# The second half of the first key weights, issued from ScalarE's DMA queue

### Which function is being tuned?

```python
def rmsnorm(x, g):
    xf = x.astype(jnp.float32)
    y = xf * lax.rsqrt(jnp.mean(xf * xf, axis=-1, keepdims=True) + EPS)
    return (y * g.astype(jnp.float32)).astype(x.dtype)
...
def mlstm_mixer(xn, state, w_in, b_gate, g_out, w_out):
    B, S, _ = xn.shape
    p = (xn @ w_in).astype(jnp.float32)
    q, k, v, o, gi, gf = jnp.split(
        p, [QK_W, 2 * QK_W, 2 * QK_W + V_W, 2 * QK_W + 2 * V_W, 2 * QK_W + 2 * V_W + H_A], axis=-1)
...
def trunk(x, C0, n0, m0, g_mix, g_ffn, g_final, a_w_in, ...):
    for i in range(DEPTH):
        xn = rmsnorm(x, g_mix[i])
...
        x = x + y.astype(x.dtype)
        x = x + swiglu(rmsnorm(x, g_ffn[i]), f_w_gu[i], f_w_down[i]).astype(x.dtype)
```

### What does the change do?

The load of the second piece of the first key weights leaves SyncE's list, where it stood between the first quarter of the chunk and the second quarter of the own frames. ScalarE's queue issues it right behind the norm weights. Size, destination and semaphore are the same.

```diff
@@ -439,7 +439,6 @@
                 if q == 0:
                     sync.dma_start(raw[:, 1, 0:2 * HALF], w_keys[0][:, 0:2 * HALF]).then_inc(loaded[1], 16)
                     first_chunk(0)
-                    sync.dma_start(raw[:, 1, 2 * HALF:4 * HALF], w_keys[0][:, 2 * HALF:4 * HALF]).then_inc(wk0_second, 16)
                 else:
                     first_chunk(q)
                     sync.dma_start(raw[:, wk_load(q), :], w_keys[q]).then_inc(loaded[wk_load(q)], 16)
@@ -1027,6 +1026,7 @@
                     .then_inc(rms_ok, 1)
 
             act.dma_start(gain[:, :], consts[:, C_GAIN:C_BIAS]).then_inc(gain_loaded, 16)
+            act.dma_start(raw[:, 1, 2 * HALF:4 * HALF], w_keys[0][:, 2 * HALF:4 * HALF]).then_inc(wk0_second, 16)
             for q in range(N_WK):
                 first_high(q)
             upper(load_of(1))
```

### What did one profiled run look like?

How to read it: one execution, slowest core, us unless ns; L and a number is a source line. 1 busy time by engine, 2 the same in 40 slices (tenths; PEclk the granted TensorE clock), 3 DMA queues, 4 the chain that set the end, 5 groups by cost and what they waited for, 6 DMA issues and landing times.

```text
span 553.3 us, 9991 instructions; the slowest of 8 cores (552.3 to 553.3 us)
## 1 busy us (share of the span) xinstructions
PE 542.4 (98%) x4249; PEld 529.1 (96%) x4249; DVE 188.5 (34%) x523; ACT 131.9 (24%) x281; POOL 3.2 (1%) x13
## 2 busy tenths in 40 slices
PE   7999999999999999999999999999999999999995
PEld 7899998888999999999999999999999999999995
DVE  3833157566546321211111332445122211111113
ACT  4755436273631200000100021132001000001000
POOL 0000000000000000000000000000000000000000
PEclk9999999999999999999999999999999999999998
DMA  8998369402433899999888878887798989889831
GB/s 217 325 330 288 106 210 290 152 33 78 126 105 97 277 281 279 288 325 273 283 273 265 267 254 254 245 252 210 221 301 259 285 269 274 266 263 275 271 97 44
DMA packets 37412, 127.35 MB, mean 230 GB/s; under 512 B 4468, under 2 KB 6904, under 8 KB 37368
## 3 DMA queue, kind: packets, MB, share of 16 engines
q1 hardware_dynamic: 36784, 125.49, 74.0%
q10 hardware_dynamic: 584, 1.22, 0.8%
HBM read 124.91 MB, written 1.78 MB: 229 GB/s over the span
## 4 chain that ended last, share of the span: by engine, by line
PE 94%; DVE 2%; DMA 2%; SPq 1%; ACT 0%; issue 0%; DVEq 0%
PE bank L511 48%; PE bank L544 24%; PE bank L722 7%; PE bank L581 6%; PE bank L521 2%; PE bank L749 2%; DMA raw<-w_keys 2%; SPq L434 1%; PE bank L922 1%; DVE acc L1292 0%; PE bank L614 0%; SPq L438 0%; PE bank L880 0%; PE bank L779 0%; DVE wk_lo L1263 0%
## 5 line engine op out<-in xcount | busy, mean ns | idle before, releaser
L511 PE MATMUL bank<-full,raw 128*128 128x144 f32 x2144 | 268.7, 286 | 0.7 <-issue 0.7
L511 PEld LDWEIGHTS bank<-full,raw 128*128 128x128 f32 x2144 | 264.6, 190 | 1.2 <-issue 0.9
L544 PE MATMUL bank<-hid,raw 128*128 128x144 f32 x704 | 86.6, 286 | 0.0
L544 PEld LDWEIGHTS bank<-hid,raw 128*128 128x128 f32 x704 | 86.4, 190 | 0.0
L1600 DVE TENSOR_TENSOR summed<-bank,rinv 128x144 f32<-128x144 f32 x44 | 13.5, 308 | 131.2 <-PE bank L511 131.1
L1192 ACT ACTIVATE sg<-summed 128x144 f32<-128x144 f32 x44 | 14.2, 323 | 148.8 <-DVE summed L1601 148.8
L1576 DVE TENSOR_TENSOR xT<-xT,bank 128x144 f32<-128x144 f32 x32 | 9.7, 304 | 103.5 <-PE bank L544 103.5
L1181 ACT ACTIVATE sq<-xT 128x144 f32<-128x144 f32 x32 | 10.3, 323 | 119.7 <-DVE xT L1576 119.7
L544 PE MATMUL bank<-gated,raw 128*128 128x144 f32 x256 | 31.5, 286 | 0.0
L1245 DVE TENSOR_TENSOR lo<-raw,hi 128x1024 fp32r<-128x1024 f32 x21 | 25.3, 1221 | 18.1 <-ACT hi L984 18.1
L544 PEld LDWEIGHTS bank<-gated,raw 128*128 128x128 f32 x256 | 31.4, 190 | 0.0
(11 more groups left out here) (275 smaller groups left out, 469.0 us busy)
## 6 DMA issues: line engine op xcount, KB each, us to landing
raw<-units SPq DMA_DIRECT2D x208, 512.0 KB, 5.1
raw<-prior_x SPq DMA_DIRECT2D x7, 512.0 KB, 4.7
raw<-prior_t SPq DMA_DIRECT2D x6, 512.0 KB, 12.4
xp<-prior_x SPq DMA_DIRECT2D x4, 512.0 KB, 11.5
raw<-w_keys SPq DMA_DIRECT2D x3, 520.0 KB, 8.3
xp_rows<-prior_x SPq DMA_DIRECT2D x2, 512.0 KB, 12.1
rows<-rows_d ACTq DMA_DIRECT2D x1, 864.0 KB, 9.2
xT<-own SPq DMA_DIRECT2D x4, 144.0 KB, 7.0
```

Source lines behind the costliest of these rows:

```text
L511: ins = pe.matmul(out, raw_piece(m)[:, k, :], x[:, k, :], start=(k == 0), stop=(k == KD - 1))
L544: ins = pe.matmul(bank[b][:, 0:TOK], raw_piece(m)[:, t % KD, :], x[:, k, :], start=(k == 0), stop=(k == nk - 1))
```

### How long did it take before?

| | before |
|---|---|
| median of 2 runs | 556.06 us (555.55 to 556.57) |
| profiled execution, its time | 555.24 us |
| profiled execution, span of the slowest core | 553.3 us (all cores 552.3 to 553.3) |
| TensorE busy | 542.4 us, 98% |
| VectorE busy | 188.5 us, 34% |
| ScalarE busy | 131.9 us, 24% |
| HBM read, written | 124.91 MB, 1.78 MB |

### What did the forecast say?

The prediction took TensorE to bound the kernel, busy for 542.4 of 553.3 us. Loads issued 0.47 us earlier, less what sharing the DMA engines eats, leave about 0.3 us gained: 555.8 us, range 554.8 to 557.0 us.

### Did it help?

Run time went up by 0.53%.

The changed kernel takes 558.26 us (median of 11 runs) against 555.15 us for the kernel before (median of 10). The ratio is 1.0053, with a 95% interval of 1.0042 to 1.0063: slower by about 3.1 us, within 2%, and above the predicted range. One slow execution of the changed kernel (657 us) and two of the kernel before (654 us) are counted in the medians and not in the ratio.

A forecast was written before the change was run, and what follows sets the result against it.

The forecast's parts named there:

- at most 2.03 us, 0.4%, can be given back: Opening: TensorE's idle time of 1.52, 0.34 and 0.17 us is the most any reordering of loads can gain.
- each later first load is issued 0.47 us earlier: SyncE's list in the opening: one issue fewer, so each later first load goes out 0.47 us sooner.
- ScalarE's extra issue costs nothing: ScalarE in the opening: the extra issue of about 0.4 us is free, as its first operation starts at 4.22 us.
- the landing of the second quarter's key weights: Opening: TensorE runs through from 11.92 us on, so this landing sets the opening's end; 0.34 us idle for it.
- the sharing of the engines eats only part of the 0.47 us: DMA engines in the opening: the moved 260 KB compete with first half and first chunk, leaving about 0.3 us gained.
- it could end slower if the first chunk of prior frames lands late: Opening, slower case: 1.3 us for 260 KB less 0.34 us idle, about 1 us more, 557.0 us.
- The base of the sum: Whole kernel: the time before the change from which the forecast started, 556.06 us.

### Why was the prediction wrong?

Main cause: with the change, two queues move the two halves of the first key weights at the same time, so the half that TensorE needs first arrives nearly with the other one, at 5.16 to 7.61 us over the cores instead of 3.99 to 5.32. On the four cores where it comes at 7 us or later TensorE stands still for 0.8 to 2.3 us behind its warm-up (products of no use that keep it busy until data comes) and then works for 3 to 6 us at 1.2 GHz; the slowest core ends 2.9 us later and the time goes from 555.15 to 558.26 us. Shown by undoing the sharing: with ScalarE issuing the second half only once the first had landed, the first half landed at 4.16 to 5.44 us (the kernel lost time elsewhere, 562.54 us, for its second half came only at 14.2 to 15.3 us); with the piece in SyncE's list directly behind the first half, the first half landed at 4.07 to 5.61 us and the kernel took 555.45 us. Shown for the clock: with nine more warm-up products, the first half just as late but the following products at full rate, it took 556.41 us. So of the 3.1 us some 1.3 (by the ratios 1.0053 and 1.0029) to 1.9 (by the medians) go with the clock, if anything more, as the longer warm-up itself starts the useful products later; the rest, some 1.4 to 1.6, goes with the late data and that later start.

Point by point:

- That at most 2.03 us, 0.4%, can be given back, the idle time of TensorE in the opening: no run gained anything, so the bound on a gain was not put to a test. It bounds no loss, and the loss was larger.
- That each later first load is issued 0.47 us earlier, and ScalarE's extra issue costs nothing: right for ScalarE, which had nothing to do until the first half landed, and for SyncE's next five loads (the first of them went from 2.58 to 2.11 us on core 1). Behind them the gain was lost on some cores: the load issued at 6.11 us before came at 6.23 on core 1, and the one at 5.71 at 6.22 on core 7.
- That the landing of the second quarter's key weights, the last load that TensorE waited for, sets the end of the opening: failed. That held for the profile before, where the first half came in time (3.99 to 5.32 us, while the products on it started at 5.13 to 6.02, behind the warm-up). It had 2.0 us to spare on some cores and next to nothing on others (5.32 against 5.29 on core 3), and was not looked at. With the change it came up to 3.6 us later on a core, and TensorE no longer waited for the second quarter's key weights on any core.
- That the sharing of the engines eats only part of the 0.47 us, with about 0.3 us gained: this is the step on which the forecast broke, as it put the first half's own delay at nothing. It weighed the moved 260 KB against the mean share of the DMA engines (0.60 and 0.77 busy), as if the room went to whatever is wanted first. Instead the moved piece took nearly half of what moved (0.24 of 0.52 MB from 3 to 6 us on the slowest core), and the halves landed there at 7.61 and 8.13 us, where they had landed at 3.99 and 8.06.
- That it could end slower if the first chunk of prior frames lands late, 557.0 us: the right kind of way, with the wrong transfer, too small a price and no term for the granted clock. The piece was priced at 1.3 us for 260 KB at 200 GB/s; on the slowest core the two queues together moved only 160 to 198 GB/s between 2 and 7 us, and the first half came 3.6 us later. The clock's 1.00, which the kernel before shows from 0 to 26 us, was left to stand. An idle stretch of 2.34 us behind the warm-up was followed by a granted clock of 0.50 from 8 to 14 us, in which eight products took 2.12 instead of 1.14 us.
- The base of the sum, 556.06 us, was the median of two runs; ten gave 555.15, so the forecast time would have been 0.9 us lower on that base, and further off.

What stays open is why the sharing makes the first half late by 3 us on some cores and hardly on others (5.16 us on core 7, 5.37 on core 0). The traces show what goes with it. In each of the three traced kernels that issue both halves at 1.19 us from two queues, exactly one core of each neighbouring pair (0 and 1, 2 and 3, 4 and 5, 6 and 7) gets its first half at 7 us or later: 1, 2, 5 and 6 with the change, 1, 3, 5 and 7 with the longer warm-up, 0, 2, 5 and 6 with the halves swapped. Between 2 and 5 us a late core moves 149 to 190 GB/s and its neighbour 229 to 259; with all early loads in one queue, before and with the piece behind the first half, all cores move 167 to 209. So on a late core a lower rate comes on top of the sharing. That the early core takes it from its neighbour fits these numbers, but no run tested it.

### What carries over to other kernels?

In this kernel a second DMA queue was no way to the front and no separate road: what it sent shared the engines with the transfers in flight, so a piece issued beside the most urgent one delayed that one (by up to 3.6 us), and a piece issued late into it waited behind the backlog of the other queue (some 9 us for 260 KB). Keep the urgent transfer and its successor in one queue, in the order in which they are wanted. In an opening, check for each landing how much later it may come before TensorE runs out of warm-up work, and price such an idle stretch with the half-rate products that follow it, on the slowest core, not on a mean one.

### What did the runs show of the hardware?

- A 260 KB piece alone in ScalarE's queue, issued at 5.44 us behind SyncE's started loads, landed some 9 us later, and none of its packets moved before 8 us; in SyncE's list, issued at 2.11 us, the same piece had landed by 8.06 us on the same core (core 1).
- The column of the granted clock does not tell on every core: on cores 5 and 6 of the changed kernel it reads 1.00 at 8 to 10 us, while eight products that started at 7.33 and 7.04 us took 2.29 us instead of 1.14. There the duration of a product of known shape is the better witness.
- In the changed kernel core 5 stood idle 1.11 us behind its warm-up and went on at half rate, where before, without that gap, the products at 8.99 us ran at full rate. The length of the gap alone does not decide: core 0 stood idle 1.68 us before the first chunk, a little later, and its next eight products took 1.14 us, the full rate.
